# Decode of 16 pairs per token and head moved to floating values in PSUM, three more expert low parts on VectorE, high parts for out2 and query split one chunk earlier

### Which function is being tuned?

```python
def peer(x, wq, keys, u_tab, v_tab):
    q = (x @ wq).reshape(B, L, PEER_HEADS, 2, D_HALF)
    s = jnp.einsum('blhpd,hpkd->blhpk', q, keys).astype(jnp.float32)
    ts, ti = lax.top_k(s, K)
    cand = ts[..., 0, :, None] + ts[..., 1, None, :]
    cs, ci = lax.top_k(cand.reshape(B, L, PEER_HEADS, K * K), K)
    e1 = jnp.take_along_axis(ti[..., 0, :], ci // K, axis=-1)
    e2 = jnp.take_along_axis(ti[..., 1, :], ci % K, axis=-1)
    experts = e1 * N_KEYS + e2
    g = jax.nn.softmax(cs, axis=-1).astype(x.dtype)
    ...
    act = jax.nn.gelu(jnp.einsum('td,tkd->tk', xt, u_tab[et])) * gt
    return jnp.einsum('tk,tkd->td', act, v_tab[et])
```

### What was edited?

The index of each pair is first copied as a float to PSUM and decoded there by scaling and rounding, in place of integer shifts and casts in SBUF; two of the intermediates (`octet`, `off`) stay in SBUF. Some steps no longer wait for the step before. VectorE's share of the low parts becomes expert chunks 24 to 35 (12 instead of 9), one after each of its twelve look-up steps; GpSimd stops at 23 and takes up again at 36. ScalarE's high parts in the loop over the out2 chunks run one chunk further ahead, so that the fourth query chunk is split inside the loop.

```diff
-N_POOL, N_HOT = 28, 37
+N_POOL, N_HOT = 24, 36
...
             for k in range(KT):
-                hi_to(START["out2"] + k + 3)
+                hi_to(START["out2"] + k + 4)
                 if k == KT - 1:
                     sqrt_table()
                 act_e.wait_ge(x_ready, 3 * KT + k + 1)
                 squared_in(7, k, real(x, k))
-            hi_to(START["wq"] + 3)
...
             link(V.tensor_copy(every..., io16...))
-            link(V.tensor_scalar(cijb[:, 0, :, :], flat, 3, None, ALU.logical_shift_right))
-            link(V.tensor_scalar(cijb[:, 1, :, :], flat, 2, None, ALU.logical_shift_right))
-            link(V.tensor_copy(cijf[:, 0:2, :, :], cijb[:, 0:2, :, :]))
-            link(V.tensor_copy(cijf[:, 2, :, :], flat))
-            row, place, off, least = (spots[:, n, :, :] for n in range(4))
-            link(V.tensor_scalar(row, cijf[:, 0, :, :], -1.0, 0.0, ALU.add, ALU.max))
-            link(V.scalar_tensor_tensor(row, cijf[:, 1, :, :], -6.0, row, ALU.add, ALU.max))
-            link(V.tensor_scalar(off, row, 8.0, 8.0, ALU.mult, ALU.add))
+            def half_bank(n):
+                return ps[:, n // 2, n % 2 * T:(n % 2 + 1) * T].rearrange("p (t n) -> p t n", t=2)
+            at, eighth, fourth, row, least, place = (half_bank(n) for n in range(6))
+            link(V.tensor_copy(at, flat))
+            V.tensor_scalar(eighth, at, 0.125, -7.0 / 16.0, ALU.mult, ALU.add)
+            link(V.tensor_scalar(fourth, at, 0.25, -3.0 / 8.0, ALU.mult, ALU.add))
+            V.tensor_scalar(octet, eighth, ROUND, -ROUND - 1.0, ALU.add, ALU.add)
+            link(V.tensor_scalar(fourth, fourth, ROUND, -ROUND - 6.0, ALU.add, ALU.add))
+            link(V.scalar_tensor_tensor(row, fourth, 0.0, octet, ALU.max, ALU.max))
+            V.tensor_scalar(off, row, 8.0, 8.0, ALU.mult, ALU.add)
+            link(V.tensor_scalar(least, row, 4.0, 24.0, ALU.mult, ALU.add))
             link(V.scalar_tensor_tensor(off, row, 16.0, off, ALU.mult, ALU.min))
-            link(V.tensor_scalar(least, row, 4.0, 24.0, ALU.mult, ALU.add))
             link(V.tensor_tensor(off, off, least, ALU.min))
-            link(V.tensor_tensor(place, cijf[:, 2, :, :], off, ALU.subtract))
-            link(V.tensor_copy(spot_b[:, 0, ...], row...))
+            link(V.tensor_tensor(place, at, off, ALU.subtract))
+            V.tensor_copy(spot_b[:, 0, ...], row...)
             link(V.tensor_copy(spot_b[:, 1, ...], place...))
```

More of the change, by code:

```diff
@@ L330, in build @@
         every = s.take(PH * TOPK * TOPK // 2).bitcast(BF16).rearrange("p (i k h) -> p i k h", i=TOPK, k=TOPK)
-        cij, cijf = s.take(3, 2, PH * TOPK), s.take(3, 2, PH * TOPK)
-        spots = s.take(4, 2, PH * TOPK)
+        octet, off = s.take(2, PH * TOPK), s.take(2, PH * TOPK)
         spot_b = s.take(2, 2, PH * TOPK // 2).bitcast(BF16)
@@ L1854, in _ @@
             dve.wait_ge(const_made, 7)
-            cijb = cij.bitcast(U32)
             flat = ciu.rearrange("p t h k -> p t (h k)")
             link(V.tensor_copy(every.rearrange("p i k h -> p i (k h)"), io16.unsqueeze(2).to_broadcast([P, TOPK, PH * TOPK])))
-            link(V.tensor_scalar(cijb[:, 0, :, :], flat, 3, None, ALU.logical_shift_right))
-            link(V.tensor_scalar(cijb[:, 1, :, :], flat, 2, None, ALU.logical_shift_right))
-            link(V.tensor_copy(cijf[:, 0:2, :, :], cijb[:, 0:2, :, :]))
@@ L1866, in _ @@
+            V.tensor_scalar(off, row, 8.0, 8.0, ALU.mult, ALU.add)
+            link(V.tensor_scalar(least, row, 4.0, 24.0, ALU.mult, ALU.add))
             link(V.scalar_tensor_tensor(off, row, 16.0, off, ALU.mult, ALU.min))
-            link(V.tensor_scalar(least, row, 4.0, 24.0, ALU.mult, ALU.add))
             link(V.tensor_tensor(off, off, least, ALU.min))
-            link(V.tensor_tensor(place, cijf[:, 2, :, :], off, ALU.subtract))
-            link(V.tensor_copy(spot_b[:, 0, :, :].rearrange("p t (k h) -> p t k h", h=PH), row.rearrange("p t (h k) -> p t k h", k=TOPK)))
+            link(V.tensor_tensor(place, at, off, ALU.subtract))
@@ L1871, in _ @@
+            V.tensor_copy(spot_b[:, 0, :, :].rearrange("p t (k h) -> p t k h", h=PH), row.rearrange("p t (h k) -> p t k h", k=TOPK))
             link(V.tensor_copy(spot_b[:, 1, :, :].rearrange("p t (k h) -> p t k h", h=PH), place.rearrange("p t (h k) -> p t k h", k=TOPK)))
```

### What does the profiler show before the change?

How to read it: one execution, slowest core, us unless ns; L and a number is a source line. 1 busy time by engine, 2 the same in 40 slices (tenths; PEclk the granted TensorE clock), 3 DMA queues, 4 the chain that set the end, 5 groups by cost and what they waited for, 6 DMA issues and landing times.

```text
span 1728.4 us, 34315 instructions
## 1 busy us (share of the span) xinstructions
PE 1696.9 (98%) x11825; PEld 1561.0 (90%) x11825; DVE 1299.0 (75%) x2503; ACT 991.6 (57%) x1665; POOL 825.7 (48%) x344
## 2 busy tenths in 40 slices
PE   9999999999999999999999998999999999999998
PEld 8999898788999998988999998999999988888887
DVE  6766787566555666869765999777878779999996
ACT  5444532455564445666554554787878646566665
POOL 4666586742776665732015782677777500000001
PEclk9999999999999999999999999999999999999999
DMA  8655454522445554444554554445444556656653
GB/s 250 208 187 184 161 188 149 189 99 98 159 147 189 187 183 157 171 147 139 178 185 158 170 183 159 147 163 167 163 168 161 177 189 196 202 194 195 201 198 110
DMA packets 85775, 296.35 MB, mean 171 GB/s; under 512 B 10484, under 2 KB 14549, under 8 KB 85542
## 3 DMA queue, kind: packets, MB, share of 16 engines
q1 hardware_dynamic: 82688, 290.82, 51.0%
q10 hardware_dynamic: 2982, 4.09, 0.8%
HBM read 293.83 MB, written 1.05 MB: 171 GB/s over the span
## 4 chain that ended last, share of the span: by engine, by line
PE 78%; issue 8%; DVE 8%; POOL 3%; ACT 2%; DMA 0%; SPq 0%; POOLq 0%; DVEq 0%; ACTq 0%
PE ps L2177 15%; PE ps L2179 14%; PE ps L2178 14%; PE ps L2720 5%; PE ps L2721 5%; PE ps L2722 5%; POOL ring_lo L609 3%; PE ps L2296 2%; PE ps L2297 2%; PE ps L2298 2%; PE ps L2763 2%; PE ps L2791 2%; PE ps L2792 2%; PE ps L2793 2%; PE ps L2416 1%
## 5 line engine op out<-in xcount | busy, mean ns | idle before, releaser
L2179 PE MATMUL ps<-h_hi,ring_lo 128*128 128x256 f32 (+1 forms) x2432 | 685.3, 282 | 0.0
L609 POOL TENSOR_TENSOR ring_lo<-ring,peer_split 128x1024 fp32r<-128x1024 f32 x120 | 291.5, 2429 | 452.9 <-ACT peer_split L728 449.9
L2179 PEld LDWEIGHTS ps<-h_hi,ring_lo 128*128 128x128 f32 x2432 | 459.4, 189 | 0.0
L609 POOL TENSOR_TENSOR ring_lo<-ring,main_hi 128x1024 fp32r<-128x1024 f32 x116 | 288.4, 2486 | 184.5 <-ACT main_hi L728 162.3
L609 POOL TENSOR_TENSOR ring_lo<-ring,more_hi 128x1024 fp32r<-128x1024 f32 x87 | 226.8, 2607 | 202.7 <-ACT more_hi L728 198.2
L2177 PE MATMUL ps<-h_hi,peer_split 128*128 128x256 f32 x1024 | 288.9, 282 | 0.0
L2178 PE MATMUL ps<-h_lo,peer_split 128*128 128x256 f32 x1024 | 287.6, 281 | 0.0
L728 ACT ACTIVATE peer_split<-ring 128x1024 fp32r<-128x1024 f32 x238 | 249.3, 1047 | 29.4 <-PE ps L2722 29.4
L728 ACT ACTIVATE main_hi<-ring 128x1024 fp32r<-128x1024 f32 x158 | 166.2, 1057 | 110.3 <-DMA ring<-in_stream 83.9
L2177 PE MATMUL ps<-h_hi,main_hi 128*128 128x256 f32 (+1 forms) x776 | 222.0, 286 | 1.9 <-DVE ring_lo L1346 1.1
L2178 PE MATMUL ps<-h_lo,main_hi 128*128 128x256 f32 (+1 forms) x776 | 218.2, 281 | 0.0
(11 more groups left out here) (521 smaller groups left out, 3821.2 us busy)
## 6 DMA issues: line engine op xcount, KB each, us to landing
ring<-in_stream SPq DMA_DIRECT2D x550, 512.0 KB, 3.3
x<-in_x SPq DMA_DIRECT2D x4, 256.0 KB, 5.3
arena<-in_decay ACTq DMA_DIRECT2D x4, 256.0 KB
arena<-in_keys ACTq DMA_DIRECT2D x1, 1024.0 KB, 5.6
out<-h SPq DMA_DIRECT2D x4, 256.0 KB, 2.7
arena<-in_mask ACTq DMA_DIRECT2D x1, 768.0 KB, 5.9
aux<-in_dft ACTq DMA_DIRECT2D x4, 72.0 KB
arena<-in_filter_w ACTq DMA_DIRECT2D x1, 260.0 KB
```

The lines of the kernel that those rows point to most:

```text
L609: nc.gpsimd.tensor_tensor(ring_lo[:, c % NS, :], ring[:, c % NS, :], hi_part(c).bitcast(F32), ALU.subtract).then_inc(lo_pool, 1)
L2179: return M(out, w_lo, parts[0], start=False, stop=stop, skip_group_check=True)
```

### How fast was the old version?

| what | value |
|---|---|
| median of 3 runs | 1727.81 us (1724.25 to 1730.6) |
| the profiled execution's own time | 1730.14 us |
| its span in the profile | 1728.4 us |
| TensorE busy | 1696.9 us, 98% of the span |
| VectorE, ScalarE, GpSimd busy | 1299.0, 991.6, 825.7 us |
| granted TensorE clock, 1042 to 1070, 1070 to 1080, 1080 to 1100 us | 1.00, 0.69, 0.90 |
| TensorE busy from 1070 to 1080 us | 1.93 us |
| step between matmuls of 256 columns, just after 1080 us and from 1084.14 us | 0.21, 0.12 us |
| the six turns of the weights at 1078.76 us | 1.54 us |
| GpSimd's four low parts of query chunks 0 to 3 | start at 902.75, 905.32, 907.86, 910.37 us |
| VectorE L1928, 128x1024 from PSUM and SBUF, 1100 to 1200 us | mean 1216 ns, with GpSimd busy 75.27 us of 100 |

### What was predicted before the run?

The prediction took TensorE, busy for 98% of the span, as the bound, so only its waits could be won. Its terms 8.1 + 2.5 + 1.4 = 12.0 us gave 1716 us, range 1711.5 to 1722.5.

### Faster or slower?

The edit saved 0.77% of the run time.

The changed kernel takes 1712.47 us (median; 1712.03 to 1713.62), the kernel before, run beside it, 1726.13 us (1724.25 to 1730.6). The ratio is 0.9923, 95% interval 0.9909 to 0.9936: 13.3 us less (11.0 to 15.7).

A forecast was written before the change was run, and what follows sets the result against it.

The forecast's parts named there:

- The decode is slow: VectorE's decode: eight steps take 2.4 to 2.7 us waiting for GpSimd; in PSUM 13 take 5 to 6, some 14 gained.
- VectorE is late because its decode stretches: Before the expert weights: decode stretching from 1021.95 to 1042.09 us makes TensorE wait 8.1 us after the last early chunk.
- VectorE then follows the high parts: Chunks 24 to 35: look-up plus low part costs 2.7 us, VectorE ends near 1066, before 1070.5; 8.1 us saved.
- The clock behind the wait: After the 8.1 us wait: clock stays up, six turns cost 0.8 us less, 18 matmuls save 1.7; together 2.5.
- The query's opening: Fourth query chunk: GpSimd starts its low part 2.5 us earlier, so TensorE's wait of 1.4 us vanishes.
- The way it could end slower: Chunk 24: mixed PSUM and SBUF steps wait for GpSimd, low part at 1047, not 1036.5; 1731 us; slower 0.05.

The follow-up runs named there:

- nine low parts from 24 on: The changed kernel with VectorE making only the low parts of chunks 24 to 32, GpSimd resuming at 33: 1716.14 us beside 1725.7, ratio 0.9948.

### Why was the prediction right, and which of its steps was off?

Some words first. ScalarE splits each weight chunk into a high part, and GpSimd or VectorE makes its low part. VectorE's look-ups run in twelve steps (compare, multiply and add up, four times), with low parts between them.

The main cause of the 13.3 us is that TensorE's wait of 8.1 us for the expert weights is gone, with the lower clock behind it, 10.7 us between the traces; what took it away is the new split of the low parts. With VectorE making those of chunks 24 to 35, one behind each of its twelve look-up steps, no look-up step is left behind the last one, and GpSimd is silent while the later look-ups run: from the start of the last low part to the finished weights it is 4.1 us in place of 10.8. The new split alone, with the old decode, took the whole wait away (1719.3 us beside 1726.2). The opening of the query gives the rest, 1.7 to 3.2 us.

- *The decode is slow because GpSimd holds up steps with SBUF operands; with PSUM operands 13 steps cost 5 to 6 us.* Right: 5.5 us for 20.1, though the trace before has seven slow steps, not eight. The same floating steps put back in SBUF took 2.4 to 2.7 us until GpSimd stopped, and 0.3 to 0.4 behind it. The Trainium skill, "SBUF — State Buffer", section "Who interferes with whom", says that GpSimd and VectorE take a shared port pair by turns, for a whole instruction, when VectorE's instruction has two SBUF inputs or uses a mode that needs both its ports; by that rule, the trace agrees (2.66 us for 0.42 with two inputs, 2.40 for 0.29 with a scalar).
- *VectorE is late because its decode stretches.* This is the step of the reasoning that fell, though not the sum. The decode in PSUM alone gained nothing (ratio 1.000, 0.9991 to 1.001): VectorE came early, stood 12.68 us for a high part, and the wait stayed 8.0 us. The forecast time still held because the new split came in the same change; the prediction counted the split only as more work for VectorE, and in so far it was lucky. What the quick decode buys is that the new split has no price: with the slow decode TensorE waits 2.4 us for chunk 24 and loses 1.6 more to the clock. So the parts do not add up one by one: the split alone gave 5.5 us, the decode alone none, the query's high parts alone 2.2, together 7.7 of the 13.3.
- *VectorE then follows the high parts and is ready 4.5 us ahead of the end of chunk 35; the 8.1 us go entirely.* They went. The margin was 1.4 us (weights ready at 1062.14, turns at 1063.54): VectorE ran 1.5 us behind the high part of chunk 35, and its last operation took 2.19 us beside GpSimd, 0.43 in the kernel before.
- *The clock behind the wait: 0.8 us in the turns, 1.7 in 18 matmuls.* Right: 10.7 us between the traces there, for 8.1 + 2.5.
- *The query's opening: 1.4 us.* The wait went. In the trace before it was followed by 4 us at a granted clock of 0.59 and 0.56, in which 24 matmuls ran for 38, another 1.7 us. The sum counted such a loss after the long wait and left it out after the short one; for this trace the term should have been 3.2 us. It is not the rule: two other traces with the old opening, one with only the decode changed and one with only the split, have the same wait with the clock at 1.00 behind it, and their opening took 1.7 us more than the changed kernel's. With 1.7 the gains add up to 12.4 us, with 3.2 to 13.9; the ratio gives 13.3 (11.0 to 15.7) and allows both. The high parts moved ahead alone gave 2.2 us (0.7 to 4.0), which allows both too.
- *The way it could end slower: VectorE reaches its first low part 10 us too late, and the time is 1731 us.* It assumed that a slow decode stays slow. GpSimd's own share ends with chunk 23 in this change, and with it what slows VectorE: with the old decode and the new split the low part of chunk 24 was 2.4 us late, and the kernel still faster.

Not settled: the extra 3.8 us between 300 and 400 us, seen in the profiles of the kernel before and of the one with the floating decode in SBUF, neither of which differs there from the rest. Open too is why the clock fell behind the 1.4 us wait in one trace and not in two others, and so how much of the 13.3 us belongs to the opening.

### What carries over to other kernels?

When a wait is put down to an engine, look behind that engine's last throttled step: work that stands there counts whole, while work ahead of it is absorbed by the throttle, so a stage made 14.6 us shorter can gain nothing. Spread the helper's duties so that the last of them coincides with the last step of the main chain, and keep the engine that blocks it silent meanwhile. Price a wait of TensorE with the matmuls that follow at the lower clock, the short waits too, but as a range: after a short wait the clock may fall in one execution and not in the next, so look at more than one trace.

### What did the runs show of the hardware?

- A chain of short VectorE steps beside back-to-back GpSimd operations advances by about one step per GpSimd operation: 2.4 to 2.7 us for steps of 0.29 or 0.42. The quick steps of the decode before all start in a pause of GpSimd (1024.36 and 1024.68 between its low parts that end at 1024.17 and start at 1025.01; 1037.90; 1040.75 and later). GpSimd pays too: a low part of 2.40 us took 3.1 to 3.3 beside look-up steps or the copy of 2,048 elements ahead of the decode.
- In PSUM a step with a scalar took 0.42 us, in SBUF, undisturbed, 0.29: for such steps PSUM is the slower place when nothing interferes. Steps with two tensors took 0.42 or 0.43 in both. One operand in PSUM was enough to keep a step of two tensors quick (L1870, 0.42).
- The length of a short idle time did not decide whether the clock fell. After 1.4 us idle in the query's opening of the trace before, 1.8 us in the floating decode in SBUF and 2.4 us with the shares alone it was 0.50 to 0.61 for about 2 to 4 us. After the same 1.4 us in the traces of the decode alone and of the shares alone, and after 1.9 us with nine low parts from 24 on, it stayed at 1.00, 18 to 20 matmuls in 2 us.
